# Head gate, unit lengths and delta gates moved beside the delta projections; products, turned columns and square-root tables put in another order; one mask left out

## The edit

Outputs of the state-space scan are added up by kind (the products within a chunk, then those with the states) into a bank that a matmul with zeros opens, and chunk 1's `G`, `CB` and their products are issued earlier, with a `CB` buffer of their own. The turns of pairs 3 and 4 stand behind the sums of the next norm, whose output has a buffer of its own, and no filling matmuls are issued there; the turns of pairs 6 and 7 stand behind six gate products; banks for the turned columns differ. A one-element square root is issued behind the squares of each norm. The head gate of the recurrence, the delta gates and the unit lengths are issued inside `delta_inputs`; the bodies of `gates_begin_act`, `gates_dve`, `gates_pe` and `gates_end_act` are those of the former `delta_gates`. The keys are turned after they have unit length. In `prepare` the multiplication by the strict mask is gone: its result is only used under other masks.

```diff
 
+    spare = Carve(tiny(16), 16)
+
+    def root_table():
+
+        act.activation(spare(1), eps, ACT.Sqrt)
+
     def few_roots(banks):
 
...
 
         def roots():
...
         at = T + 32 * pair + 16 * w
-        return psum[7 if pair < 2 else 3][:, at:at + 16]
+        return psum[TURN_BANK[pair]][:, at:at + 16]
 
     def background_turn_pe(pair):
         pe.wait_ge(summed, sums_after[(pair + 1) * 2 * KB - 1])
-        if pair > 2:
-            pe.wait_ge(sums_biased, pair)
         for w, room in enumerate(ROOM_OF[pair]):
...
-                if c:
-                    dve.wait_ge(m_done, 4)
                 for d in range(2):
-                    dve.tensor_tensor(CB[d][:, g, :], psum[(0 if c else 6) + g][:, 0:P], tri[d], MUL).then_inc(cb_done, 1)
+                    dve.tensor_tensor(CB[c][d][:, g, :], psum[(4 if c else 6) + g][:, 0:P], tri[d], MUL).then_inc(cb_done, 1)
...
                 make_M(0, 1)
+                make_G(1, 0)
             elif step == 15:
                 make_L(1, 1)
+                mask_CB(1)
             elif step == 16:
                 make_xdt(1, 0)
                 make_xdt(1, 1)
+                make_G(1, 1)
 
         def after_dve():
-            make_G(1, 0)
-            make_G(1, 1)
-            mask_CB(1)
             make_M(1, 0)
             make_M(1, 1)
-            add_y(0)
             make_CE(1, 0)
             make_CE(1, 1)
+            add_y(0)
...
-        def outputs(c, heads):
-            n = 2 + c
-            for h in heads:
-                g, e, pp = h // 4, h % 4, slice(64 * (h // 4), 64 * (h // 4) + 64)
-                pairs = []
+        def output(c, h, stop, a, b):
+            g, e = h // 4, h % 4
+            out_ = psum[(2 if c else 6) + g][64 * (h % 2):64 * (h % 2) + 64, (e // 2) * P:(e // 2 + 1) * P]
+            return mm(out_, a, b, start=False, stop=stop, skip_group_check=True)
+
+        def outputs_begin(c):
+            pe.wait_ge(zeroed, 1)
+            for g in range(2):
+                mm(psum[(2 if c else 6) + g][:, 0:T], zero, par[:, 0:T], start=True, stop=False, skip_group_check=True)
+
+        def outputs_within(c, d, g):
+
+            for h in range(4 * g, 4 * g + 4):
+                output(c, h, False, xdt[c][d][:, h, :], M[c][d][:, h, :])
+
+        def outputs_state(c):
+
+            for h in range(8):
+                pp = slice(64 * (h // 4), 64 * (h // 4) + 64)
                 for d in range(2):
-                    pairs += [(xdt[c][d][:, h, :], M[c][d][:, h, :]),
-                              (H[d][order[d].index(n) - 2][pp, e, :], CE[c][d][pp, e, :])]
-                ins = product(psum[(2 if c else 6) + g][64 * (h % 2):64 * (h % 2) + 64, (e // 2) * P:(e // 2 + 1) * P], pairs)
-            if heads[-1] == 7:
-                ins.then_inc(y_out, 1)
+                    ins = output(c, h, d == 1, H[d][order[d].index(2 + c) - 2][pp, h % 4, :], CE[c][d][pp, h % 4, :])
+            ins.then_inc(y_out, 1)
...
+            elif step == 14:
+                pe.wait_ge(state_added, 12)
+                products_CB(1, 4)
             elif step == 15:
-                pe.wait_ge(state_added, 12)
                 pe.wait_ge(ce_exp, 2)
+                outputs_begin(0)
                 pe.wait_ge(m_done, 4)
+                pe.wait_ge(steps_in, stepped["xdt", 0, 1])
+                for d in range(2):
+                    outputs_within(0, d, 0)
+            elif step == 16:
+                for d in range(2):
+                    outputs_within(0, d, 1)
+            elif step == 17:
                 pe.wait_ge(ce_done, 2)
-                pe.wait_ge(steps_in, stepped["xdt", 0, 1])
-                outputs(0, (0, 1, 2))
-            elif step == 16:
-                outputs(0, (3, 4, 5))
+                outputs_state(0)
 
         def after_pe():
             pe.wait_ge(exped, UNITS)
@@ -1253,16 +1277,18 @@
             pe.wait_ge(prob_copied, UNITS)
             pe.wait_ge(att_copied, UNITS)
             decays(1, 1, (2, 3))
+            pe.wait_ge(cb_done, 8)
             products_CE(1, 0, 4)
             products_CE(1, 1, 5)
-            outputs(0, (6, 7))
-            pe.wait_ge(decays_exp, 6)
-            products_CB(1, 0)
             pe.wait_ge(decays_exp, 8)
-            pe.wait_ge(m_done, 8)
+            outputs_begin(1)
+            pe.wait_ge(steps_in, stepped["xdt", 1, 1])
+            for d in range(2):
+                pe.wait_ge(m_done, 6 + 2 * d)
+                outputs_within(1, d, 0)
+                outputs_within(1, d, 1)
             pe.wait_ge(ce_done, 4)
-            pe.wait_ge(steps_in, stepped["xdt", 1, 1])
-            outputs(1, tuple(range(8)))
+            outputs_state(1)
...
         def on_act():
             for g in range(2):
                 act.activation(sq[:, 2 * g:2 * g + 2, :], y[:, 2 * g:2 * g + 2, :], ACT.Square).then_inc(sq_done, 1)
+            root_table()
+            for g in range(2):
                 act.wait_ge(sum_done, s0 + g + 1)
                 act.activation(rs[:, g, :], psum[g][:, 0:T], ACT.Sqrt, bias=eps, scale=1.0 / T).then_inc(std_done, 1)
...
-    for pair in range(2, 5):
-        background_turn_pe(pair)
-        background_turn_dve(pair)
-
-
-
+    background_turn_pe(2)
+    background_turn_dve(2)
+
+
+
+    h_sc = take(KB * T).rearrange("p (k t) -> p k t", k=KB)
     sq, rstd = norm_room()
-    act.wait_ge(sums_biased, 5)
-    stats(x, h, sq, rstd, x_added, busy=2)
-    modulated(h, "norm_mix1", mods[1], 0, 1, 0)
+    act.wait_ge(sums_biased, 3)
+    stats(x, h_sc, sq, rstd, x_added)
+    background_turn_pe(3)
+    background_turn_pe(4)
+    modulated(h_sc, "norm_mix1", mods[1], 0, 1, 0)
+    background_turn_dve(3)
+    background_turn_dve(4)
...
-        background_turn_dve(6)
-        background_turn_dve(7)
...
             sums_x()
-            background_turn_pe(6)
-            background_turn_pe(7)
...
+            pe.wait_ge(std_done, r_before + 3)
+            background_turn_pe(6)
+            background_turn_pe(7)
             pe.wait_ge(normed_done, x_normed)
...
+                if c == 1:
+                    pe.wait_ge(sums_biased, 8)
...
+            dve.wait_ge(sums_turned, 8)
+            background_turn_dve(6)
+            background_turn_dve(7)
...
+        def squares():
             act.activation(sq, flat(o), ACT.Square).then_inc(sq_done, 1)
+            root_table()
+
+        def roots():
...
+        def sums():
...
+        def spread():
...
+        return squares, roots, sums, spread, invert, outputs
+
...
-    head_gate(qh, gsil, "hg_norm", feats[:, 0:4, :], Carve(flat(lf), 2048))
...
+    meet()
+
+
+
+    take.at = mark0 + 8 * T
...
+    sq_hg, rs_hg, sq_all = take(4 * T), take(4 * T), take(6 * 512)
+    take.at = mark3
...
+    k_unit, p_unit = few_roots(6)
+    lengths_of = [flat(dq[:, 2 * i:2 * i + 2, :]) for i in range(2)] + [dk[:, j, :] for j in range(4)]
+    length_columns = ([[4 * i + n for n in range(4)] for i in range(2)] +
+                      [[8 + 4 * n + j for n in range(NT)] for j in range(4)])
+
+    def squares_act(o):
+        at = o * T if o < 4 else 4 * T + (o - 4) * TT
+        n = T if o < 4 else TT
+        act.wait_ge(dn_silu, o + 1)
+        act.activation(sq_all[:, at:at + n], dq[:, o, :] if o < 4 else dk[:, o - 4, :], ACT.Square).then_inc(sq_done, 1)
+
+    def length_sums_pe(o):
+        if o == 0:
+            pe.wait_ge(gated, 2)
+        pe.wait_ge(sq_done, q_unit + o + 1)
+        if o < 4:
+            at, columns = o * T, [2 * o, 2 * o + 1]
+        else:
+            at, columns = 4 * T + (o - 4) * TT, [8 + 4 * n + o - 4 for n in range(NT)]
+        for n, c in enumerate(columns):
+            ins = mm(psum[6][:, c:c + 1], sq_all[:, at + n * P:at + (n + 1) * P], ones[:, 0:1])
+        if o == 7:
+            ins.then_inc(sum_done, 1)
+
+    def length_roots_act():
+        act.wait_ge(sum_done, s_unit + 1)
+        act.activation(root, psum[6][:, 0:24], ACT.Sqrt, bias=eps).then_inc(std_done, 1)
+
+    def length_roots_dve():
+        dve.wait_ge(std_done, r_unit + 1)
+        dve.reciprocal(root, root).then_inc(roots_known, 1)
+
+    def length_spread_pe(i):
+        pe.wait_ge(roots_known, k_unit + 1)
+        if i >= 2:
+            pe.wait_ge(l2_done, i - 1)
+        for n, c in enumerate(length_columns[i]):
+            ins = mm(psum[6 + i % 2][:, n * P:(n + 1) * P], root[:, c:c + 1].broadcast_to([P, P]), ident)
+        ins.then_inc(roots_spread, 1)
+
+    def lengths_dve(i):
+        dve.wait_ge(roots_spread, p_unit + i + 1)
+        dve.scalar_tensor_tensor(lengths_of[i], lengths_of[i], P ** -0.5 if i < 2 else 1.0, psum[6 + i % 2], MUL,
+                                 MUL).then_inc(l2_done, 1)
 
     def delta_inputs():
         def parts(o):
...
                 product(psum[o % 4][:, n0:TT], block_rows(tile, (o % TB) * P, n0, TT)).then_inc(dn_out, 1)
+                if o == 0:
+                    hg_sums()
+                elif o == 1:
+                    hg_spread()
```

(202 more changed lines are left out.)

38 lines of the change are left out of this document (8 added, 30 removed).

## What the kernel has to compute

```python
def ssd_scan(xs, dt, a, bm, cm, h0):            # chunks of 128, both directions
    ...
    cb = jnp.einsum('bclgn,bcsgn->bcgls', cc, bc)
    y_diag = jnp.einsum('bcgls,bgecls,bcsgep->bclgep', cb, segsum_exp(a_cs), xdt)
    ...
    y_off = jnp.einsum('bclgn,bgecl,cbgepn->bclgep', cc, jnp.exp(a_cs), h_in)
    y = (y_diag + y_off).reshape(b, t, nh, p)

def modulate(h, shift, scale): return h * (1 + scale) + shift

def gated_head_norm(o, gate, w):
    y = rms_norm_2(o, w) * jax.nn.silu(gate)

def prep(cols, conv_fn):                        # in deltanet_branch
    qkv = jax.nn.silu(conv_fn(jnp.concatenate([q, k, v], axis=-1), conv_w))
    q = l2_normalize(to_heads(q, DN_HEADS)) * (DN_HEAD_DIM ** -0.5)
    k = l2_normalize(to_heads(k, DN_HEADS))
    beta = jax.nn.sigmoid(b_logit).transpose(0, 2, 1)
    log_a = (-jnp.exp(a_log[d]) * jax.nn.softplus(a_logit + dt_bias[d])).transpose(0, 2, 1)

def gated_delta_chunk_scan(q, k, v, beta, log_a, s0):
    a_mat = jnp.where(strict, bn[..., :, None] * kk * decay, 0.0) + jnp.eye(DN_CHUNK)
    sol = lax.linalg.triangular_solve(a_mat, rhs, left_side=True, lower=True, unit_diagonal=True)
    ...
```

## The kernel as it stood

| | before |
|---|---|
| time, median of 3 runs | 2031.12 us |
| lowest and highest run | 2024.23 and 2032.27 us |
| the profiled execution | 2024.56 us, its span 2022.6 us |
| mean granted TensorE clock | 0.927 |
| PE busy | 1845.1 us (91%) |
| PE weight loads busy | 1529.7 us (76%) |
| DVE busy | 1212.3 us (60%) |
| ACT busy | 585.8 us (29%) |
| POOL busy | 108.1 us (5%) |
| DMA | 313.90 MB, mean 155 GB/s |

### One profiled run, no edit

The page is one execution under the profiler, slowest core; times in us unless marked ns, Lnnn a source line. Parts: engine busy times, 40 slices in busy tenths (PEclk is TensorE's granted clock), DMA queues, the critical chain, the costliest instruction groups (busy, mean ns, idle before and its releaser), DMA issues. The chain is left out here.

```text
span 2022.6 us, 24078 instructions
## 1 busy us (share of the span) xinstructions
PE 1845.1 (91%) x9866; PEld 1529.7 (76%) x9866; DVE 1212.3 (60%) x1879; ACT 585.8 (29%) x715; POOL 108.1 (5%) x252
## 2 busy tenths in 40 slices
PE   7999888999999899999998888688798899989996
PEld 2667557999888789988886564678797778878885
DVE  1465723899736389882224757366674355478884
ACT  1122212333210143331552211300001244366662
POOL 0210000111010010000002300000000000000000
PEclk9897969999889999998999989679899899999999
DMA  9761004588735457760032001000000246388891
GB/s 393 262 259 64 1 0 167 213 322 320 288 126 228 187 207 281 280 271 1 1 147 103 1 1 63 1 1 1 1 1 1 103 163 234 125 312 318 342 355 66
DMA packets 39553, 313.90 MB, mean 155 GB/s; under 512 B 4384, under 2 KB 4384, under 8 KB 20896
## 3 DMA queue, kind: packets, MB, share of 16 engines
q1 hardware_dynamic: 20736, 243.35, 30.6%
q0 software_dynamic: 18720, 69.21, 9.2%
HBM read 311.50 MB, written 1.05 MB: 155 GB/s over the span
## 5 line engine op out<-in xcount | busy, mean ns | idle before, releaser
L151 PE MATMUL bank<-arena,ring 128*128 128x256 f32 (+2 forms) x1520 | 381.2, 413 | 16.9 <-PEq L224 4.8
L151 PEld LDWEIGHTS bank<-arena,ring 128*128 128x128 f32 x1520 | 288.4, 195 | 104.3 <-issue 53.8
L151 PE MATMUL bank<-arena 128*128 128x128 f32 (+5 forms) x2132 | 317.6, 306 | 48.4 <-DVE arena L1895 12.5
L151 PEld LDWEIGHTS bank<-arena 128*128 128x128 f32 (+3 forms) x2132 | 266.5, 196 | 87.5 <-issue 33.7
L151 PE MATMUL bank<-ffn_in_parts,gate_up_high 128*128 128x512 f32 x704 | 248.3, 395 | 0.0
L2687 DVE TENSOR_TENSOR expert_low<-ring,expert_high 128x2048 fp32r<-128x2048 f32 x96 | 215.5, 2287 | 46.8 <-ACT expert_high L2683 46.8
L151 PE MATMUL bank<-ffn_in_parts,ring_low 128*128 128x256 f32 x704 | 197.4, 280 | 0.0
L2683 ACT CAST expert_high<-ring 128x2048 fp32r<-128x2048 f32 x96 | 178.4, 1911 | 61.5 <-PE bank L151 59.2
L151 PE MATMUL bank<-par,arena 128*128 128x1 f32 (+6 forms) x856 | 155.6, 322 | 19.1 <-DVE mod L454 6.8
L151 PEld LDWEIGHTS bank<-par,arena 128*128 128x128 f32 (+1 forms) x856 | 135.1, 243 | 39.0 <-issue 18.9
L434 DVE SCALAR_TENSOR_TENSOR arena<-arena,silu_c 128x1024 f32<-128x1024 f32 x126 | 156.0, 1279 | 8.1 <-DMA arena<-back 8.1
(11 more groups left out here) (308 smaller groups left out, 2368.7 us busy)
## 6 DMA issues: line engine op xcount, KB each, us to landing
ring<-stream SPq DMA_DIRECT2D x43, 3072.0 KB, 10.8
ring<-moe SPq DMA_DIRECT2D x96, 1024.0 KB, 4.9
arena<-back POOLq DMA_DIRECT2D x128, 512.0 KB, 5.0
par<-params SPq DMA_DIRECT2D x1, 2818.0 KB, 17.3
ring<-stream SPq DMA_DIRECT2D x1, 2048.0 KB, 25.1
x<-xin SPq DMA_DIRECT2D x1, 1024.0 KB, 5.0
arena<-ctx SPq DMA_DIRECT2D x1, 1024.0 KB, 7.0
arena<-ctx POOLq DMA_DIRECT2D x1, 1024.0 KB, 5.0
```

The source lines that it names most:

```text
L151: return pe.matmul(out_, lhsT, rhs, start=start, stop=stop, **kw)
```

## On the chip

The kernel now needs 3.2% less time.

The changed kernel takes 1962.47 us (median of 4 runs, 1958.42 to 1968.19); the kernel before takes 2027.67 us beside it (4 runs, 2023.62 to 2032.27). The ratio is 0.968, 95% interval 0.9644 to 0.9716: faster by about 65 us. The forecast took 52 us off 2031 us; about 3 us of the 17.5 us by which it is off lie in that starting point, the rest in the gain.

The account below looks back on a forecast made before the run. TensorE bounds the whole (91% busy), but where the change acts, chains between meetings do, with TensorE idle or at reduced clock. Sum: 15+2+10+5+15+5 = 52 us off 2031, so 1980 us, range 1964 to 1998.

Parts of the forecast that it names:

- the 64 output records: First mixer, behind the attention: about 5 us idle go, records from 19.78 to about 10 us at full clock; about 15 us gained.
- The norm behind the mixer: Norm behind the first mixer's outputs: its squares, now together, give 2 us.
- The turns of pairs 3 and 4: Ahead of a norm, about 7 us each at half clock; moved beside its 7 us of scaling, 10 us gained.
- The turns of pairs 6 and 7: They leave a stretch with 4.82 us idle; matmuls paid later at full clock, 3.6 us each; 5 us net gained.
- The head gate, gates and lengths beside the projections: Head gate's 11 us and 31 us of lengths and gates move beside the projections, no free room; 15 of 42 us gained.
- The strict mask: Eight mask multiplications of 0.69 us stood in VectorE's chain; removing them gains 5 us.
- The small square roots: Table loads already stood before their waits, so these bring nothing.
- The strongest way to the other side: Projections turn TensorE-bound, stretch by 42 us; outputs stay at half clock, moved turns delay what follows: 2035 us; slower 0.02.

## Looking back

### Why the direction was right and the forecast gain too small

**The main cause of the 65 us.** The largest part of the gain is in the first mixer, 32.0 us of the 66.2 us between the spans, and most of that is the order of the output products of the state-space scan: TensorE no longer changes between products over 128 rows and over 64 rows at every step, and neighbouring products write different halves of the partitions. This is worth 18.7 to 20.3 us. The next parts are 17.1 us from the work put beside the delta projections, 12.0 us from the turns of pairs 3 and 4, and 8.1 us in the delta rule. With the products issued head by head again, and the matrices still early, the kernel took 1982.57 us instead of 1962.47; with only the order changed in the kernel before, it took 2007.38 us against 2031.29. The stage is counted from the transposes of the last attention unit but two to the mixer's output projection. PE before:

```profile
240.23 0.66 PE L1344 MATMUL bank<-par,arena 128*128 128x128 f32 x4 [1.80 <-DVE arena L1313]
...
305.83 27.89 PE L151 MATMUL bank<-arena,ring 128*128 128x256 f32 x128 [1.02 <-DVE arena L1410]
```

And after:

```profile
238.26 0.66 PE L1370 MATMUL bank<-par,arena 128*128 128x128 f32 x4 [1.80 <-DVE arena L1339]
...
273.84 26.38 PE L151 MATMUL bank<-arena,ring 128*128 128x256 f32 x121 [1.06 <-DVE arena L1439]
```

| kernel | the stage, us |
|---|---|
| before | 65.6 |
| only the order changed | 45.3 |
| matrices early, products head by head | 54.3 |
| matrices early, products by kind, even heads ahead of odd ones | 42.1 |
| the change | 35.6 |

Order is worth 18.7 to 20.3 us, early matrices 9.7 to 11.3 us, and together they make the 30.0 us of this stage; the other 2.0 of the 32.0 us lie ahead of it, where executions of the same code lay up to 3.2 us apart.

**The step that failed: how the 64 output records were priced.** The products of chunk 1's outputs leave 64 records in the trace. The prediction took them at 19.78 us, halved that for the clock, added 5 us of idle time, and had 15 us. Both of these came roughly as forecast: 5.9 us of idle time went, and in the old order at clock 1.00 the records took 11.59 us. But the prediction read the move to "by kind" as bookkeeping that only costs two opening products, and priced it at nothing. In its sum this is the term of 15 us; with what the order saves, the first mixer's stage measured 30 us. The runs split the 16.2 us that these records lost:

| the 64 records of chunk 1 | us | saved |
|---|---|---|
| before: head by head, clock 0.50 | 19.78 | |
| head by head, clock 1.00 | 11.59 | 8.2, clock |
| by kind, even heads ahead of odd ones, clock 1.00 | 5.82 | 5.8, changes of form |
| by kind, halves in turns (the change) | 3.54 | 2.3, halves |

The arithmetic closes on the loads: before, one product is a pair of loads (0.29 us) and a pause (0.33 us), and 32 x 0.62 us = 19.8 us; at full clock it is 0.19 + 0.17 us, and 32 x 0.36 us = 11.5 us. The rows for this were in the profile of before, in the idle time in front of every pair of `LDWEIGHTS` whenever `128*64` and `64*64` follow each other, here at clock 1.00:

```profile
255.10 0.19 PEld L151 LDWEIGHTS bank<-arena 64*64 64x64 f32 x2 [0.17 <-issue]
255.46 0.19 PEld L151 LDWEIGHTS bank<-arena 128*64 128x64 f32 x2 [0.17 <-issue]
```

"TensorEngine Tiling (Array Packing)" in the Trainium skill, section "Key Properties", says that a change of the tiling mode drains TensorE, and that different tiles work on their own. The traces agree with both: 0.33 us without a load per change at clock 0.50 and 0.17 us at 1.00, and 5.82 against 3.54 us when neighbours go to different tiles.

Chunk 0's products saved in the same way inside the attention steps, where the prediction had nothing. From the transposes to the 64 records of chunk 1 it is 33.3 us before and 21.1 us after; of these 12.2 us, 5.9 were the idle time. With the products head by head again in the changed kernel, the attention steps up to chunk 1's own products took 22.4 us instead of 14.7.

**The norm behind the mixer, 2 us for its squares standing together:** 1.6 us came (12.5 to 10.9 us from VectorE's last additions to `y` to the projection), but not by the squares. With only the order of the products changed, and the norm as before, it took 10.9 us too; with the squares together and the products head by head it took 13.0 us. TensorE's first 12 records there took 2.93 us before and with the products head by head, and 1.60 us in the changed kernel and with the order alone. The number was right by luck.

**The turns of pairs 3 and 4, 10 us:** 12.0 us came. The mechanism was right: they ran beside the norm's scaling. Their 64 records took 9.10 us in the new place at a granted clock of 0.78, where 32 had taken 6.96 us at 0.50. No run undid this part.

**The turns of pairs 6 and 7, 5 us:** nothing came, and this term failed too. The prediction had them paid later "at full clock, 3.6 us each". Behind the gate products they and the 16-column products beside them ran at a granted clock of 0.61 and took 13.5 us more than the latter alone, which gave back the 12.5 us won ahead. Put back in the old place the kernel took 1963.65 us against 1962.47 for the change, and the stretch from the norm's sums to the recurrence 177.7 against 177.1 us. Why the clock falls there with TensorE busy all the time wasn't tried. In the kernel before, 32 such records took 3.63 us directly behind wider products and 6.96 us after a pause; the prediction took the smaller of these two numbers for a place where it didn't hold.

**The head gate, gates and lengths beside the projections, 15 of 42 us:** 17.1 us came. As forecast this was no free room. VectorE's period for a block of 512 columns grew; its convolutions in the changed kernel (timeline of DVE: start, duration, operation, count, idle before):

```profile
1171.04 0.35 DVE L2291 TENSOR_SCALAR arena<-arena,par 128x256 f32<-128x256 f32 x1 [1.47 <-ACT arena L2244]
...
1178.76 0.35 DVE L2291 TENSOR_SCALAR arena<-arena,par 128x256 f32<-128x256 f32 x1 [1.89 <-ACT arena L2244]
...
1186.47 0.35 DVE L2291 TENSOR_SCALAR arena<-arena,par 128x256 f32<-128x256 f32 x1 [1.89 <-ACT arena L2244]
```

That is 7.71 us where it was 7.05 us before (1235.22 to 1242.28), about the 0.5 us per block that was forecast. The three pieces of the stage show where the gain is:

| from, to | before, us | after, us |
|---|---|---|
| meeting behind the recurrence, first convolution | 16.7 | 14.8 |
| first convolution, end of the last | 81.1 | 90.0 |
| end of the last convolution, `prepare` | 33.3 | 9.0 |

The head gate, 11 us in the sum, brought only 1.9 us, as the first convolution still comes nearly as late behind the meeting. The convolutions stretched by 9.0 us; 3.9 of them are one longer gap, around the reciprocal of the lengths' square roots (12.3 us between two blocks instead of 8.4). Nearly all of the gain is the 24.3 us of lengths and gates that no longer stand behind the convolutions. TensorE took over less than the 20 to 28 us assumed: beside the projections it was busy for 90.0 us instead of 73.6. These come from the two traces; no run undid this part.

**The strict mask, 5 us:** 8.1 us came between the start of `prepare` and the output projection, but not all by the mask. In each of the two rounds the stretch from the multiplication ahead of the masks to the step behind them took 8.6 us instead of 10.6, so the mask itself is worth 4.1 us, where 5 were forecast. Another 2.8 us came ahead of the masks in the first round, where TensorE now starts at full clock (8 records in 1.06 us, where they took 1.92 us). Of the rest, two places with shorter records are seen in the traces: 8 records of the inverses in 1.16 us instead of 2.08, and 16 of the head gate at the end in 2.06 us instead of 3.02. Another 2.1 us were lost from the output projection to the end; no run was made for them, and the four timed runs of the changed kernel lie 10 us apart.

**The small square roots:** they brought nothing to see, as forecast. In both traces the table load stands right behind the squares, ahead of the wait for their sums.

With the first mixer priced by the later runs (30 us) and the turns of pairs 6 and 7 at nothing, the same sum is 30 + 10 + 0 + 15 + 5 = 60 us, or 1971 us. The strongest way to the other side was a projection stage that stretches by all of the 42 us it takes in. That didn't happen: from the first product of the projections to the end of the last convolution it is 104.9 us instead of 87.0, so it stretched by 18 us.

### What to carry to other kernels

Ahead of pricing a reordering of matmuls, look at the tile forms in the weight loads' timeline: where `128*64` and `64*64` take turns, each change showed a pause of 0.17 to 0.33 us here, so grouping by form can be worth more than the clock. Let neighbours of a 64-column form write different halves of the partitions. A transfer of small products to another place has to be priced at the clock that such products get there, not at the clock of the large ones beside them.

### What the runs showed of the hardware that was not expected

- A change between products over 128 and over 64 rows costs a pause of 0.33 us at granted clock 0.50 and 0.17 us at 1.00, and the same 64 records took 11.59 us with 32 products in turns and 5.82 us with one change, both at 1.00.
- Products of 64 columns whose outputs alternate between the two halves of the partitions took 3.54 us for 64 records, against 5.82 us with the halves apart; their weight loads over 128 rows took 0.054 against 0.097 us each on average.
- With TensorE busy for 23.00 of 23.00 us on one-column and 16-column products, the granted clock was 0.61; over the 45 us ahead of it, nearly all 256-column products, it was 1.00.
